# An input projection in 512-column units with one split weight buffer, its 48 last tokens first and in plain fp32

## The edit

A unit becomes a token tile times a whole kind (512 columns), six blocks of nine units. The 48-row tile comes first in each kind; its product is a plain fp32 matmul of unsplit tokens with the raw weights, two column halves of 256 side by side on output partitions 0-47 and 64-111. The eight full tiles keep the three fp32r products, now 512 columns wide. There is one buffer for each weight part, split in eight chunks of 512 columns; a chunk is written as soon as the last tile's products of the kind before have read it. Units of two column blocks are no longer interleaved. The staging tiles `nat` are two of 512 columns instead of four of 256.

```diff
-    BW = 256
-    NB = 6 * 512 // BW
+    BW = 512
+    NB = len(KINDS)
...
+    TILES = [FULL] + list(range(FULL))
+    HALF_W = BW // 2
+    units = [(b, t) for b in range(NB) for t in TILES]
...
-    NAT = 4
+    NAT = 2
...
-    wh = [st.enter_context(nc.sbuf_tensor(f"w_hi{i}", [P, KC, BW], F32R, side="right")) for i in range(2)]
-    wl = [st.enter_context(nc.sbuf_tensor(f"w_lo{i}", [P, KC, BW], F32R, side="right")) for i in range(2)]
+    wh = st.enter_context(nc.sbuf_tensor("w_hi", [P, KC, BW], F32R, side="right"))
+    wl = st.enter_context(nc.sbuf_tensor("w_lo", [P, KC, BW], F32R, side="right"))
...
+        def split_w(b, c):
+            if c % (KC // 2) == 0:
+                act.wait_ge(w_in[c // (KC // 2)], 16 * (b + 1))
+            if b >= 1 and c < KC - 1:
+                act.wait_ge(w_used, (KC - 1) * (b - 1) + c + 1)
+            elif b >= 1:
+                act.wait_ge(proj_full, NT * b)
+            nc.scalar.activation(wh[:, c, :], w[c // (KC // 2)][:, c % (KC // 2), :], ACT.Copy).then_inc(w_hi_ready, 1)
...
             keep_proj(u)
-            if u in split_at:
-                split_w(*split_at[u])
+            if i == NT - 2 and b + 1 < NB:
+                for c in range(KC):
+                    split_w(b + 1, c)
...
+        def last_rows(u):
+            b = units[u][0]
             if b == 0:
-                pe.wait_ge(xl_ready, 2 * (t + 1))
+                pe.wait_ge(xh_ready, 2)
             if u >= NPS:
                 pe.wait_ge(proj_kept, u - NPS + 1)
             for c in range(KC):
                 if u == 0 and c == KC - 3:
                     transpose_x(1)
...
+                if c % (KC // 2) == 0:
+                    pe.wait_ge(w_in[c // (KC // 2)], 16 * (b + 1))
+                raw = w[c // (KC // 2)][:, c % (KC // 2), :]
+                for n in range(2):
+                    last = nc.tensor.matmul(psP[64 * n:64 * n + LAST, u % NPS, 0:HALF_W], xf[:, c, :],
+                                            raw[:, HALF_W * n:HALF_W * n + HALF_W], start=(c == 0), stop=(c == KC - 1))
+            last.then_inc(proj_full, 1)
+
+        def products(u):
...
+            for c in range(KC):
+                if i == 1:
+                    pe.wait_ge(w_lo_ready, KC * b + c + 1)
+                tok = slice(P * t, P * t + P)
                 for x, y, first, final in ((xh, wh, c == 0, False), (xh, wl, False, False),
                                            (xl, wh, False, c == KC - 1)):
-                    last = nc.tensor.matmul(psP[0:m, u % NPS, 0:BW], x[:, c, tok], y[b % 2][:, c, :],
+                    last = nc.tensor.matmul(psP[:, u % NPS, :], x[:, c, tok], y[:, c, :],
                                             start=first, stop=final)
+                if i == NT - 1 and b + 1 < NB and c < KC - 1:
+                    last.then_inc(w_used, 1)
...
-            for c in range(2):
+            for c in range(HP):
                 last = nc.tensor.transpose(psQ[:, n % 2, c * m:c * m + m],
                                            nat[u % NAT][0:m, P * c:P * c + P], ident[0:m, 0:m])
```

More of the change, by code:

```diff
@@ L206, in project @@
     KINDS = [("sb", "q"), ("sb", "k"), ("sb", "v"), ("df", "k"), ("df", "v"), ("df", "q")]
-    BW = 256
-    NB = 6 * 512 // BW
+    BW = 512
+    NB = len(KINDS)
     def kind_of(b):
[L211 to L224, removed]
+        return KINDS[b]
+    TILES = [FULL] + list(range(FULL))
+    HALF_W = BW // 2
+    units = [(b, t) for b in range(NB) for t in TILES]
     qk_units = [u for u, (b, t) in enumerate(units) if kind_of(b)[1] != "v"]
@@ L241, in project @@
     gmix = sb(st, "gmix", [P, D])
[L242 to L249, removed]
-    wh = [st.enter_context(nc.sbuf_tensor(f"w_hi{i}", [P, KC, BW], F32R, side="right")) for i in range(2)]
-    wl = [st.enter_context(nc.sbuf_tensor(f"w_lo{i}", [P, KC, BW], F32R, side="right")) for i in range(2)]
+    xh = sb(st, "xn_hi", [P, KC, FULL * P], F32R)
+    xl = sb(st, "xn_lo", [P, KC, FULL * P], F32R)
+    xf = sb(st, "xn_last", [P, KC, LAST])
+    w = [sb(st, "w", [P, KC // 2, BW])[:, :, :],
+         g["qT_df"][:, 1:3, :].rearrange("p n (c m) -> p (n c) m", m=BW)]
+    wh = st.enter_context(nc.sbuf_tensor("w_hi", [P, KC, BW], F32R, side="right"))
+    wl = st.enter_context(nc.sbuf_tensor("w_lo", [P, KC, BW], F32R, side="right"))
     nat = [sb(st, f"nat{i}", [P, BW]) for i in range(NAT)]
-    rot = sb(st, "rot", [P, 2, 4, 16])
+    rot = sb(st, "rot", [P, 2, 2 * DFH, 16])
     ss = sb(st, "ss", [P, NT])
@@ L264, in project @@
     x_in = [sem(st, f"x_in{i}") for i in range(2)]
-    w_in = [sem(st, f"w_in{i}") for i in range(4)]
+    w_in = [sem(st, f"w_in{i}") for i in range(2)]
+    w_used = sem(st, "w_used")
     w_hi_ready, w_lo_ready = sem(st, "w_hi_ready"), sem(st, "w_lo_ready")
@@ L278, in project, with x_loads @@
     w_dram = A["w_in"][0].rearrange("(c p) n -> p c n", p=P)
-    def x_loads(t):
-        return sum(2 if s in (0, FULL) else 1 for s in range(t % 2, t + 1, 2))
+    def x_loads(i):
+        return sum(2 if TILES[s] in (0, FULL) else 1 for s in range(i % 2, i + 1, 2))
     def chunks(half):
@@ L290, in _, with load_x @@
     def _(sp):
-        def load_x(t):
-            if t >= 2:
-                sp.wait_ge(xT_full, t - 1)
+        def load_x(i):
+            t = TILES[i]
+            x, done = xt[i % 2], x_in[i % 2]
+            if i >= 2:
+                sp.wait_ge(xT_full, i - 1)
             if t == 0:
-                sp.dma_start(xt[0][0:META, :], A["meta_tokens"]).then_inc(x_in[0], 16)
-                sp.dma_start(xt[0][META:P, :], x_rows[0:P - META, :]).then_inc(x_in[0], 16)
+                sp.dma_start(x[0:META, :], A["meta_tokens"]).then_inc(done, 16)
+                sp.dma_start(x[META:P, :], x_rows[0:P - META, :]).then_inc(done, 16)
             elif t < FULL:
-                sp.dma_start(xt[t % 2][:, :], x_rows[P * t - META:P * t + P - META, :]).then_inc(x_in[t % 2], 16)
+                sp.dma_start(x[:, :], x_rows[P * t - META:P * t + P - META, :]).then_inc(done, 16)
             else:
-                sp.dma_start(xt[t % 2][0:NS, :], xs_rows).then_inc(x_in[t % 2], 16)
-                sp.dma_start(xt[t % 2][NS:LAST, :], x_rows[SEQ - TAIL:SEQ, :]).then_inc(x_in[t % 2], 16)
+                sp.dma_start(x[0:NS, :], xs_rows).then_inc(done, 16)
+                sp.dma_start(x[NS:LAST, :], x_rows[SEQ - TAIL:SEQ, :]).then_inc(done, 16)
         def load_w(b, half):
[L304 to L309, removed]
+            if b >= 1:
+                sp.wait_ge(w_lo_ready, KC * (b - 1) + KC // 2 * (half + 1))
+                sp.wait_ge(proj_full, NT * (b - 1) + 1)
+            col = 512 * COLUMNS.index(kind_of(b))
+            sp.dma_start(w[half], w_dram[:, chunks(half), col:col + BW]).then_inc(w_in[half], 16)
         load_x(0)
@@ L316, in _ @@
         load_x(1)
-        load_w(1, 0)
-        load_w(1, 1)
         load_x(2)
@@ L321, in _ @@
             sp.dma_start(lamv[:, n, :], A[name].broadcast_to([P, DFD])).then_inc(lam_in, 16)
-        for t in range(3, NT):
-            load_x(t)
-        for b in range(2, NB):
+        for i in range(3, NT):
+            load_x(i)
+        for b in range(1, NB):
             for half in range(2):
@@ L330, in _, with square, keep_xT @@
         nc.scalar.preload_act_table_set("natural_log_exp_and_others")
-        def square(t):
+        def square(i):
+            t = TILES[i]
             m = rows_of(t)
[L334 to L337, removed]
+            act.wait_ge(x_in[i % 2], 16 * x_loads(i))
+            if i >= 1:
+                act.wait_ge(squared, i)
+            nc.scalar.activation(junk[0:m, :], xt[i % 2][0:m, :], ACT.Square,
                                  accum_out=ss[0:m, t:t + 1]).then_inc(squared, 1)
[L340 to L345, removed]
+        def split_w(b, c):
[6 more added lines that the diff above has]
+            nc.scalar.activation(wh[:, c, :], w[c // (KC // 2)][:, c % (KC // 2), :], ACT.Copy).then_inc(w_hi_ready, 1)
+        def keep_xT(i):
+            t = TILES[i]
             m = rows_of(t)
-            act.wait_ge(xT_full, t + 1)
+            act.wait_ge(xT_full, i + 1)
             for n in range(2):
-                nc.scalar.activation(xh[:, chunks(n), P * t:P * t + m],
-                                     psX[:, n, 0:4 * m].rearrange("p (c m) -> p c m", c=4),
+                out = xf[:, chunks(n), :] if t == FULL else xh[:, chunks(n), P * t:P * t + P]
+                nc.scalar.activation(out, psX[:, n, 0:4 * m].rearrange("p (c m) -> p c m", c=4),
                                      ACT.Copy).then_inc(xh_ready, 1)
@@ L359, in keep_proj @@
             if not uses_nat(u):
-                cols = slice(BW * (b % 2), BW * (b % 2) + BW)
-                nc.scalar.activation(g["vtail_" + group][0:TAIL, cols], ps[NS:LAST, :], ACT.Copy)
-                nc.scalar.activation(g["vnew_" + group][0:NS, cols], ps[0:NS, :], ACT.Copy).then_inc(proj_kept, 1)
+                cols = slice(0, BW)
```

(137 more changed lines are left out.)

8 lines of the change are left out of this document (4 added, 4 removed).

## What the kernel has to compute

```python
def project(xn, w_in, pos):
    proj = jnp.einsum('btd,dc->btc', xn, w_in)
    idx = [SB_WIDTH, 2 * SB_WIDTH, 3 * SB_WIDTH, 3 * SB_WIDTH + DF_QK, 3 * SB_WIDTH + 2 * DF_QK]
    sb_q, sb_k, sb_v, df_q, df_k, df_v = jnp.split(proj, idx, axis=-1)
    ...
    df_q = partial_rope(df_q.reshape(B, T, 2 * DF_HEADS, DF_DIM), pos)
    df_k = partial_rope(df_k.reshape(B, T, 2 * DF_HEADS, DF_DIM), pos)
...
    xn = rms_norm(h, norm_mix_g)
    sb_q, sb_k, sb_v, df_q, df_k, df_v = project(xn, w_in, q_pos)
```

## Baseline

| what | before |
|---|---|
| median of 3 runs (lowest, highest) | 1257.06 us (1252.77, 1257.79) |
| the profiled execution: its time, its span | 1250.28 us, 1248.4 us |
| projection's first and last matmul (L574) | about 14.2 and 350.1 us |
| TensorE busy in 0-20, 20-40, 40-60, 100-200, 200-300 us | 7.75, 15.87, 20.00, 100.00, 100.00 us |
| granted clock in the same stretches | 1.00, 0.91, 1.00, 1.00, 1.00 of 2.4 GHz |
| high part of 1024 weight columns on ScalarE (L343), low part on VectorE (L450), one | 1050, 1225 ns |
| ScalarE, 128x512 out of PSUM (L349); VectorE, 128x512 low part (L458) | 596, 686 ns |

### Profiler output for the unedited kernel

One profiled execution on the slowest core, in us unless ns is written; L12 is line 12 of the kernel. 1 busy time (PEld: TensorE's weight loads), 2 busy tenths in 40 slices (PEclk: granted clock), 3 DMA queues, 4 the chain that ended last, 5 costly groups with the idle time before them and its releaser, 6 DMA issues. The chain is left out here.

```text
span 1248.4 us, 22205 instructions
## 1 busy us (share of the span) xinstructions
PE 1105.7 (89%) x8235; PEld 772.1 (62%) x8236; DVE 539.0 (43%) x1066; ACT 474.9 (38%) x916; POOL 274.1 (22%) x393
## 2 busy tenths in 40 slices
PE   4999999999967999999798689994699999789926
PEld 4999999999945666666555568883233333233302
DVE  4442103412355677777454354447132332223217
ACT  4331122122124676676554332211534443343412
POOL 1001221221012233567400021111122222112113
PEclk9999999999968999999999999996799999899968
DMA  6312222221050000000095452215898899999547
GB/s 195 108 44 74 75 81 74 79 88 62 1 201 3 9 10 10 10 17 11 13 329 176 154 188 85 73 45 200 345 390 328 332 390 415 405 391 385 201 183 275
DMA packets 72993, 201.51 MB, mean 161 GB/s; under 512 B 11033, under 2 KB 31769, under 8 KB 64720
## 3 DMA queue, kind: packets, MB, share of 16 engines
q1 hardware_dynamic: 61056, 169.63, 37.1%
q0 software_dynamic: 11856, 30.75, 6.6%
HBM read 176.11 MB, written 32.37 MB: 167 GB/s over the span
## 5 line engine op out<-in xcount | busy, mean ns | idle before, releaser
L574 PE MATMUL psP<-w_hi,xn_hi 128*128 128x256 f32 (+1 forms) x864 | 248.7, 288 | 3.1 <-DVE xn_lo L458 2.0
L574 PE MATMUL psP<-w_hi,xn_lo 128*128 128x256 f32 (+1 forms) x864 | 243.1, 281 | 0.0
L574 PE MATMUL psP<-w_lo,xn_hi 128*128 128x256 f32 (+1 forms) x864 | 242.9, 281 | 0.0
L2240 PE MATMUL psG<-w_gu,xgT 128*64 x384 | 177.8, 607 | 14.3 <-DVE xgT L2349 9.6
L2242 PE MATMUL psG<-gu_right,xgT 128*64 128x512 f32 x384 | 177.8, 607 | 0.0
L574 PEld LDWEIGHTS psP<-w_hi,xn_hi 128*128 128x128 f32 (+1 forms) x864 | 157.6, 182 | 4.1 <-DVE xn_lo L458 2.4
L574 PEld LDWEIGHTS psP<-w_hi,xn_lo 128*128 128x128 f32 (+1 forms) x864 | 158.3, 183 | 0.0
L574 PEld LDWEIGHTS psP<-w_lo,xn_hi 128*128 128x128 f32 (+1 forms) x864 | 157.5, 182 | 0.0
L369 ACT ACTIVATE nat<-psP 128x256 f32<-128x256 f32 (+1 forms) x104 | 40.0, 384 | 229.9 <-PE psP L574 229.9
L2240 PEld LDWEIGHTS psG<-w_gu,xgT 128*64 128x64 f32 x384 | 51.1, 139 | 117.5 <-issue 117.5
L2291 ACT ACTIVATE gu_right<-w_gu 128x1024 f32 x100 | 102.2, 1050 | 51.8 <-DMA w_gu<-in_w_up 31.5
(11 more groups left out here) (313 smaller groups left out, 1949.7 us busy)
## 6 DMA issues: line engine op xcount, KB each, us to landing
w_gu<-in_w_gate SPq DMA_DIRECT2D x32, 1024.0 KB, 8.6
w_gu<-in_w_up SPq DMA_DIRECT2D x32, 1024.0 KB, 9.1
w_dn<-in_w_down SPq DMA_DIRECT2D x32, 1024.0 KB, 8.8
w<-in_w_in SPq DMA_DIRECT2D x18, 512.0 KB, 3.6
y<-expert_rows SPq DMA_DIRECT2D x16, 512.0 KB, 11.0
Kc<-in_cache_sb_k SPq DMA_DIRECT2D x4, 1024.0 KB, 6.9
Vc<-in_cache_sb_v SPq DMA_DIRECT2D x8, 512.0 KB, 8.3
Kc<-in_cache_diff_k SPq DMA_DIRECT2D x4, 1024.0 KB, 10.6
```

The costliest lines, as they stand in the source:

```text
L574: last = nc.tensor.matmul(psP[0:m, u % NPS, 0:BW], x[:, c, tok], y[b % 2][:, c, :], start=first, stop=final)
L2240: nc.tensor.matmul(psG[0:HALF_T, :].rearrange("p (o g f) -> p o g f", o=1, g=2), xgT[:, c, 0:HALF_T], gu5[:, ds(left % RING, 1), :, c, :], ...
```

## Timing with the edit

Change in run time: -1.4%.

The changed kernel takes 1238.51 us, the median of 6 runs (1234.15 to 1242.9), where the kernel before takes 1256.84 (6 runs). The ratio is 0.986, 95% interval 0.9831 to 0.9889: faster by 18.3 us. The profiled execution of the changed kernel took 1234.15 us with a span of 1232.3 us.

The account below looks back on a forecast made before the run. TensorE was taken to bound the projection. Savings of 8 us (full tiles), 12 (48 rows) and 2 (breaks) make 22, against 0 to 4 lost at the start: net 20 us, about 1237 us, range 1227 to 1250.

Parts of the forecast that it names:

- TensorE's saving comes off the end: Projection: TensorE is busy without a gap from 40 to 340 us, so its savings come off the end almost one for one.
- The 48 rows, 12 us said: 48-row tile: 32.7 us of matmuls before, 20.6 us in plain fp32 halves side by side, about 12 us saved.
- The full tiles, 8 us said: Full tiles: 1152 wide matmuls cost 263 us where 2304 narrow ones cost 271, about 8 us saved.
- 2 more for half as many breaks: Projection on TensorE: half as many breaks between matmuls and transposes give perhaps 2 us more.
- The start, 0 to 4 us of loss said: First kind: waits for 2 MB of weights before the second token tile is loaded; 0 to 4 us lost.
- No wait at the changes of kind: Changes of kind: split follows TensorE chunk by chunk, 3.5 us of 48-row products cover its tail; next to no wait.
- The way to a slower kernel: Single buffer refilled late: 6 us at five changes plus 4 at start, about 34 us waits, 1269 us; slower 0.06.

## Afterwards

### Why the prediction was right

**The main cause.** The kernel became 18.3 us faster (1256.84 to 1238.51 us) because TensorE, which bounds the projection, has less to do there, and the larger part of it is the 48-row tile. Its three fp32r products took about 5.5 us in each of six kinds (the 512-column groups of the output), two units of 2.74 us; two halves in plain fp32 side by side, on raw weights, take 3.59 us. In the last five kinds that is 9.4 of 14.7 us. With the 48 rows put back into fp32r products alone the kernel took 1248.69 us, 10.2 us more (11.8 us by the ratios to the kernel before, 0.9954 and 0.986). That put-back also widened the token tiles; against a kernel with the wider token tiles alone, attention started 10.7 us later (349.60 and 338.95 us). The new arithmetic is not the whole gain: with the 48 rows in fp32r and the full tiles in 256-column matmuls again the kernel took 1247.0 us, where the kernel before took 1254.8 us beside it, and attention started 4.1 us earlier than in the kernel before. Which of the new order of units, the single buffer and the wider drains gives that was not separated.

**TensorE's saving comes off the end: right.** The prediction said that what TensorE saves in the projection is saved at the end almost one for one. Attention's first matmul came 19.0 us earlier, and the median fell by 18.3 us.

**The 48 rows, 12 us said: 9.4 us in the last five kinds, 11.3 at most.** The 11.3 hold if the first kind saves as much, which is doubtful (see the start, below). The step was that a pass of 256 columns side by side takes half of the 0.43 us that 512 columns take. It takes 0.22 us (1.76 us for eight), not 0.215. Plain fp32 does not pay without the halves side by side. With plain fp32 in one matmul of 512 columns a chunk, a 48-row unit took 7.00 us, more than the 5.63 us of fp32r at this width, and the kernel took 1247.75 us. Three fp32r products side by side were not tried. The Trainium skill, "TensorEngine Tiling (Array Packing)", section Theoretical Speedup, gives up to a factor of two where a dimension is at most 64, as the 48 columns of the stationary operand (the token tile) are here; the trace agrees, 7.00 against 3.59 us. The Trainium skill, "FP8 and Floating Point Precision", section TensorE Precision Notes, says that true fp32 goes through the array four times; the trace agrees in the time, as 512 columns took 0.87 us in plain fp32 (3.47 us for four) and 0.229 us in fp32r.

**The full tiles, 8 us said and 2 more for half as many breaks: 6.4 us in all.** This is a mis-sized term. The 8 us came from a narrow matmul's 0.118 us, a distance read over 18 starts; read from the drains of whole units it is 2.813 / 24 = 0.1172 us, and the wide one 0.2289. The breaks gave nothing: two transposes between units lengthened a 256-column unit from 2.81 to 3.04 us before, and four lengthen it from 5.49 to 5.95 us now, so each transpose costs 0.11 us either way. With the full tiles' matmuls cut back to 256 columns alone, the kernel took 1245.63 us and attention started 7.2 us later.

**Part of the 6.4 us is not the width.** The same 24 wide matmuls took 5.49 us with token tiles of 1024 columns a chunk and 5.55 us with 1072, shown by widening the tiles alone. Narrow ones took 5.65 and 5.59 us. The kernel before had narrow matmuls on 1072-column tiles, 5.63 us for its two units. By moving the 48 rows out of these tiles the change made them 1024 wide, which for wide matmuls is 0.06 us times 48, 2.9 us, of the 6.4. The width at 1072 columns makes 1.6 us (5.59 to 5.55 us a unit), and the other 1.9 us (5.63 to 5.59) came with what else changed and were not separated. As narrow matmuls lose by the 1024 columns, these shares hold only in this order of steps. The prediction knew nothing of this and was lucky that the 512-column rows it read, from another stage, had the faster rate. It is also the main reason why undoing both parts cost 14.9 us at attention's start and not 12.5 + 7.2. What it is in the layout that sets the rate, row length or addresses, was not separated.

**The start, 0 to 4 us of loss said: 1 to 3 us of gain.** The prediction held that the first kind waits longer for its weights before the second token tile is loaded. The first product of the second token tile starts at 26.11 us, about as before (25.62), but by then the 48 rows of a whole kind are done, where before one 256-column unit was. The first kind ended 4.0 us earlier than before. Were 3.0 of them the saving of any later kind, the start would be worth 1 us; but with both parts of the arithmetic undone it still ended 3.1 us earlier, so most of the 4.0 us seems to come from the start itself. The 48 rows of the first kind stand in front of a wait: TensorE is idle while the second tile is loaded and normalised, from about 15.6 to 19.2 us, and a shorter product only lengthens that. With the longer fp32 product of 512 columns in one piece the first kind ended 2.4 us earlier, not later, although its 48 rows took 3.4 us more. This is why that kernel lost 14.7 us at attention's start and not the 20 that were expected of it. Of the 2.4 us 1.6 are a fall of the clock to 1.2 GHz between 26 and 30 us in the changed kernel's traced execution, which did not come with the wider token tiles alone, at about the same waits; its cause stays open.

**No wait at the changes of kind: right.** The way to a slower kernel was that the single weight buffer would be refilled too late, at 6 us a change. The last low part is ready at 133.68 us, and the first one is needed at 136.66. TensorE shows no wait there even with the 48 rows on the split weights, as it takes the chunks in the order in which they are refilled.

So the mechanism held, and the forecast of 1237 us came as close as it did by luck, with errors that nearly cancel: 3.6 us too much for the full tiles and their breaks, 0.7 to 2.6 too much for the 48 rows, and about 3 to 5 us too little at the start.

### What to carry to other kernels

A tile with few rows as the stationary operand, 48 here, is a case of its own: plain fp32 in two halves side by side beat three fp32r products here (3.59 against 5.63 us), while plain fp32 in one piece lost (7.00). Read the rate of a matmul from the distance of whole units, not from a few starts, and look at the operands' layout before a rate from another stage is carried over. One buffer was enough here, where both its writer and its reader go through it chunk by chunk in the same order and at nearly the same pace, about 0.66 us a chunk on ScalarE and 0.69 us of products. Work that stands in front of a wait for data, as in the first kind, is not worth the same as work elsewhere: 3.4 us more of it did not lengthen that kind.

### What the runs showed of the hardware that was not expected

- The layout of the token tile changes the rate of matmuls that read it as the stationary operand: with rows of 1072 columns instead of 1024, and what lies behind them moved, 24 wide fp32r matmuls went from 5.49 to 5.55 us and 48 narrow ones from 5.65 to 5.59.
- Doubling a matmul's width saved little: 0.2344 us for two of 256 columns before, 0.2289 for one of 512. In the same layout it was 0.16 us a unit of 24 wide matmuls at 1024 columns and 0.03 us at 1072.
- At nearly the same work and waits, the clock fell to 1.2 GHz in one execution and not in another: the first full tile's 24 matmuls took 7.28 us in the changed kernel and 5.75 us with the wider token tiles.
- The granted clock of the first 25 us does not always fit the distances. With the wider token tiles it is 1.00 from 20 to 25 us, but pairs of plain fp32 halves start 0.43 us apart there (weight loads at 21.45, 21.88 and 22.31 us), as in the changed kernel at 0.50 from 20 to 22 us; later, at 1.00, a pair takes 0.22 us.
